# Squares of two chunks added on GpSimd in fp32 before TensorE sums them

**Profile.** The page is one execution under the profiler, slowest core; times in us unless marked ns, Lnnn a source line. Parts: engine busy times, 40 slices in busy tenths (PEclk is TensorE's granted clock), DMA queues, the critical chain, the costliest instruction groups (busy, mean ns, idle before and its releaser), DMA issues.

```text
span 3087.1 us, 47928 instructions; the slowest of 8 cores (3066.3 to 3087.1 us)
## 1 busy us (share of the span) xinstructions
PE 2750.1 (89%) x15832; PEld 1348.3 (44%) x15832; DVE 1619.1 (52%) x3070; ACT 860.9 (28%) x1699; POOL 428.8 (14%) x502
## 2 busy tenths in 40 slices
PE   2899999979996999999867999999678779999986
PEld 1344554434443455454423444454344434444443
DVE  2345444567885444444554555445666745464445
ACT  3411111242124311111344111114577654111123
POOL 1100000110001000000121100000677620000000
PEclk9789999989998999999988999999899989999998
DMA  9333312223422444132200536422200022122202
GB/s 192 92 50 60 55 23 47 42 35 57 74 42 54 74 70 69 31 60 35 42 14 7 96 57 101 67 47 35 53 3 15 9 34 42 21 42 42 42 14 103
DMA packets 39245, 158.06 MB, mean 51 GB/s; under 512 B 3616, under 2 KB 7328, under 8 KB 29344
## 3 DMA queue, kind: packets, MB, share of 16 engines
q0 software_dynamic: 24336, 127.12, 24.9%
q1 hardware_dynamic: 14672, 27.88, 3.1%
HBM read 272.52 MB, written 13.51 MB: 93 GB/s over the span
## 4 chain that ended last, share of the span: by engine, by line
PE 72%; DVE 8%; issue 7%; ACT 5%; POOL 4%; DMA 3%; DVEq 1%; ACTq 0%; POOLq 0%; SPq 0%
PE bk L752 48%; PE bk L787 19%; DVE TMPA L1079 2%; DVE X L1010 2%; PE bk L821 2%; DMA ring<-wffn 1%; PE bk L804 1%; POOL TMPA L1301 1%; ACT Hb L968 1%; ACT sq L956 1%; ACT adar L979 1%; POOL ab L1319 1%; DMA adar<-wada 1%; DVE TMPA L1211 1%; PE bk L887 1%
## 5 line engine op out<-in xcount | busy, mean ns | idle before, releaser
L752 PE MATMUL bk<-Hb,ring 128*128 128x512 bf16 (+2 forms) x8720 | 1805.6, 360 | 43.3 <-DVE TMPA L1211 14.0
L752 PEld LDWEIGHTS bk<-Hb,ring 128*128 128x128 bf16 x8720 | 825.2, 99 | 920.6 <-issue 146.0
L787 PE MATMUL bk<-ab,ring 128*128 128x512 bf16 (+2 forms) x3520 | 767.5, 358 | 32.1 <-DVE X L1010 16.7
L1109 DVE TENSOR_TENSOR ab<-sg,bk 128x512 bf16<-128x512 f32 (+2 forms) x440 | 273.4, 621 | 985.5 <-PE bk L752 872.4
L942 ACT ACTIVATE sg<-bk 128x512 f32<-128x512 f32 (+2 forms) x440 | 238.5, 542 | 1524.2 <-PE bk L752 1519.7
L1010 DVE SCALAR_TENSOR_TENSOR X<-bk,Gb,X 128x512 f32<-128x512 f32 x768 | 566.8, 749 | 127.9 <-PE bk L787 80.8
L787 PEld LDWEIGHTS bk<-ab,ring 128*128 128x128 bf16 x3520 | 327.8, 99 | 380.5 <-issue 81.5
L821 PE MATMUL bk<-sq,ONES 128*128 128x512 bf16 (+2 forms) x280 | 104.1, 408 | 162.8 <-ACT sq L956 127.7
L968 ACT ACTIVATE Hb<-TMPA,MODALL,Ab 128x512 bf16<-128x512 f32 (+1 forms) x256 | 188.0, 769 | 215.3 <-DVE TMPA L1079 208.4
L1286 POOL DMA_DIRECT2D adar<-wada x72 | 38.5, 535 | 1038.6 <-PE bk L752 780.0
L1079 DVE TENSOR_TENSOR TMPA<-X,rs 128x512 f32<-128x512 f32 (+1 forms) x240 | 162.7, 706 | 30.4 <-POOL ab L1319 14.1
(11 more groups left out here) (113 smaller groups left out, 1216.0 us busy)
## 6 DMA issues: line engine op xcount, KB each, us to landing
ring<-wffn POOLq DMA_DIRECT2D x60, 1024.0 KB, 16.2
adar<-wada POOLq DMA_DIRECT2D x74, 512.0 KB, 5.9
X<-xin SPq DMA_DIRECT2D x4, 2048.0 KB, 15.5
ring<-wconv POOLq DMA_DIRECT2D x8, 1024.0 KB, 12.7
y<-X SPq DMA_DIRECT2D x8, 1024.0 KB, 4.2
ring<-wffn POOLq DMA_DIRECT2D x12, 512.0 KB, 9.9
ring<-wada POOLq DMA_DIRECT2D x6, 512.0 KB, 16.7
adar<-rope SPq DMA_DIRECT2D x4, 512.0 KB, 4.1
```

Of the source, the lines that this page charges most:

```text
L752: ins = e.matmul(out, w(kk), mv(kk), start=kk == 0, stop=kk == 7)
L787: ins = e.matmul(b[:, :t.n], Wd[:, f, u.i * 128:(u.i + 1) * 128], AB[u.ab % 2][:, f, :t.n], start=f == 0, stop=f == F - 1)
L1109: e.tensor_tensor(out=AB[u.ab % 2][:, u.i, :t.n], in0=SG[u.sg % 2][:, :t.n], in1=bank("U", u.U)[:, :t.n], op=ALU.mult).then_inc(u_read, 1)
```

**Timings so far.**

| | before |
|---|---|
| median of 3 runs | 3074.25 us (3072.79 to 3075.64) |
| profiled execution, its own time | 3088.66 us |
| its span, slowest core (core 3) | 3087.1 us |
| spans of the eight cores | 3066.3 to 3087.1 us |
| mean granted TensorE clock by core | 0.950 to 0.960 of full |
| TensorE (PE) busy | 2750.1 us, 89% |
| VectorE (DVE) busy | 1619.1 us, 52% |
| ScalarE (ACT) busy | 860.9 us, 28% |
| GpSimd (POOL) busy | 428.8 us, 14% |
| chain that ended last | PE 72%, DVE 8%, issue 7%, ACT 5%, POOL 4% |

**Task.**

```python
def _rmsnorm(x, g):
    x32 = x.astype(jnp.float32)
    y = x32 * lax.rsqrt(jnp.mean(x32 * x32, axis=-1, keepdims=True) + EPS)
    return (y * g.astype(jnp.float32)).astype(x.dtype)
...
h = _modulate(_rmsnorm(x, p['norm_g'][layer, 0]), sh1, sc1)
x = x + 0.5 * g1[:, None, :] * _swiglu(h, p['w_ffn_gate'][layer, 0], p['w_ffn_up'][layer, 0], p['w_ffn_down'][layer, 0])
```

**Patch.** In the first norm (tiles 2 to 4), the norms after the first FFN and after the convolution (all tiles) and the K/V norm (tiles 1 to 3), ScalarE squares the odd chunk of a pair into an fp32 buffer, GpSimd squares the even one into another, GpSimd adds both into a bf16 square buffer, and one ones-matmul takes the pair. A sum comes in the order behind the next pair's units. The other tiles of the first and of the K/V norm go to ScalarE alone. The two fp32 buffers lie in the K/V storage, which grows by 60 bf16 columns.

```diff
 def span(u):
...
-            ... "sq": 0.6 * w, "rs": 2.6 + 1.2 * w, ...
+            ... "sq": 0.6 * w, "sp": 2.2 * w, "rs": 2.6 + 1.2 * w, ...
...
     def squares(nm, t):
+        paired = nm.sub == (0, 0) and t.ti > 1 or nm.sub in ((0, 1), (0, 2)) or nm.sub == "kv" and t.ti in (1, 2, 3)
         out = []
         for j in range(8):
-            out.append(Unit("sq", t, j, norm=nm))
-
-            out[-1].pool = nm.sub not in ((1, 2), "final") and (nm.sub != (0, 0) or t.ti > 1) and j % 2 == 0
-            if j:
-                out.append(Unit("nm", t, j - 1, norm=nm))
-        return out + [Unit("nm", t, 7, norm=nm)]
+            if paired and j % 2 == 1:
+                out.append(Unit("sq", t, j, norm=nm))
+                out.append(Unit("sp", t, j, norm=nm))
+                if j > 1:
+                    out.append(Unit("nm", t, j - 2, norm=nm))
+            elif not paired:
+                out.append(Unit("sq", t, j, norm=nm))
+                if j:
+                    out.append(Unit("nm", t, j - 1, norm=nm))
+        out.append(Unit("nm", t, 7, norm=nm))
+        for u in out:
+            u.paired, u.pool = paired, not paired and nm.sub not in ((0, 0), (1, 2), "final") and u.i % 2 == 0
+        return out
...
-        KV = sb("KV", [128, 9220], BF16)
+        KV = sb("KV", [128, 9280], BF16)
...
+        SF = [KVF[:, 3616 + 512 * i:4128 + 512 * i] for i in range(2)]
...
                 elif kind == "nm":
-                    if u.i == 0 and u.N >= 1:
+                    first = u.i == (1 if u.paired else 0)
+                    if first and u.N >= 1:
                         e.wait_ge(n_read, u.N)
                     e.wait_ge(*sq_of[u.no])
-                    e.matmul(..., start=u.i == 0, stop=u.i == 7).then_inc(sq_used, 1)
+                    e.matmul(..., start=first, stop=u.i == 7).then_inc(sq_used, 1)
...
+                elif kind == "sq" and u.paired:
+                    e.wait_ge(*u.x)
+                    if u.sp:
+                        e.wait_ge(sqp_full, u.sp)
+                    e.activation(out=SF[u.i % 2][:, :t.n], in_=X[:, u.i, t.c0:t.c0 + t.n], func=AF.Square).then_inc(sf_full, 1)
                 elif kind == "sq" and not u.pool:
...
                 elif kind == "rs":
-                    e.wait_ge(sq_used, 8 * (u.no + 1))
+                    e.wait_ge(sq_used, sums_end[u.no])
...
+                    if blk == 10:
+                        e.wait_ge(sqp_full, last_sp)
...
+                elif kind == "sp":
+                    e.wait_ge(*u.x)
+                    if u.sp_before:
+                        e.wait_ge(sqp_full, u.sp_before)
+                    xs = X[:, u.i - 1, t.c0:t.c0 + t.n]
+                    e.tensor_tensor(out=SF[0][:, :t.n], in0=xs, in1=xs, op=ALU.mult).then_inc(sf_own, 1)
+                    if u.no >= 2:
+                        e.wait_ge(sq_used, u.no - 1)
+                    e.wait_ge(sf_full, u.sf)
+                    e.wait_ge(sf_own, u.sp)
+                    e.tensor_tensor(out=SQ[u.no % 2][:, :t.n], in0=SF[0][:, :t.n], in1=SF[1][:, :t.n], op=ALU.add).then_inc(sqp_full, 1)
                 elif kind == "sq" and u.pool:
```

More of the change, by code:

```diff
@@ L73, in span @@
     return {"gu": 3.6 * w, "dn": 0.22 * f * w, "cina": 3.6 * w, "cinb": 1.8 * w, "co": 0.45 * w, "kk": 1.8 * w, "vv": 0.9,
-            "qq": 1.8 * w, "oo": 1.8 * w, "sq": 0.6 * w, "rs": 2.6 + 1.2 * w, "hh": 0.95 * w, "hs": 4.0, "yo": 0.75 * w, "ada": 0.5}.get(u.kind, 0.0)
+            "qq": 1.8 * w, "oo": 1.8 * w, "sq": 0.6 * w, "sp": 2.2 * w, "rs": 2.6 + 1.2 * w, "hh": 0.95 * w, "hs": 4.0, "yo": 0.75 * w, "ada": 0.5}.get(u.kind, 0.0)
 def spread(main, side, end=1.0):
@@ L472, in build @@
         sq_full, sqp_full, sq_used, rs_full = sem("sq_full"), sem("sqp_full"), sem("sq_used"), sem("rs_full")
+        sf_full, sf_own = sem("sf_full"), sem("sf_own")
         tmp_full, h_done, hs_done = sem("tmp_full"), sem("h_done"), sem("hs_done")
@@ L547, in build @@
         z_end, z_no = {}, {}
-        sq_of, n_sq_by = {}, [0, 0]
+        sq_of, n_sq_by, sums_end = {}, [0, 0], []
+        n_sf = n_sp = last_sp = n_nm = 0
         ab_md, mod_md = {}, {}
@@ L616, in build @@
             if u.kind == "sq":
-                if u.i == 0:
-                    sums_no[u.norm.no, ti] = n_sq // 8
+                u.x, u.sp = x_now[ti, u.i], last_sp
+                if u.paired:
+                    n_sf += 1
+                else:
+                    u.no = n_sq
+                    n_sq += 1
+                    n_sq_by[u.pool] += 1
+                    sq_of[u.no] = (sqp_full if u.pool else sq_full, n_sq_by[u.pool])
+            if u.kind == "sp":
+                n_sp += 1
+                u.x, u.sf, u.sp, u.sp_before = x_now[ti, u.i - 1], n_sf, n_sp, last_sp
                 u.no = n_sq
                 n_sq += 1
-                n_sq_by[u.pool] += 1
-                sq_of[u.no] = (sqp_full if u.pool else sq_full, n_sq_by[u.pool])
-                u.x = x_now[ti, u.i]
+                n_sq_by[1] += 1
+                last_sp = n_sq_by[1]
+                sq_of[u.no] = (sqp_full, last_sp)
             if u.kind == "nm":
-                u.N = sums_no[u.norm.no, ti]
-                u.no = 8 * u.N + u.i
+                u.N, u.no = len(sums_end), n_nm
+                n_nm += 1
+                if u.i == 7:
+                    sums_end.append(n_nm)
             if u.kind == "rs":
@@ L817, in _ @@
                 elif kind == "nm":
-                    if u.i == 0 and u.N >= 1:
+                    first = u.i == (1 if u.paired else 0)
+                    if first and u.N >= 1:
                         e.wait_ge(n_read, u.N)
                     e.wait_ge(*sq_of[u.no])
-                    e.matmul(bank("N", 0)[:, :t.n], ONES[:, :], SQ[u.no % 2][:, :t.n], start=u.i == 0, stop=u.i == 7).then_inc(sq_used, 1)
+                    e.matmul(bank("N", 0)[:, :t.n], ONES[:, :], SQ[u.no % 2][:, :t.n], start=first, stop=u.i == 7).then_inc(sq_used, 1)
                 elif kind == "kk":
```

**Effect.** Slower: a run takes 1.1% more time than it did.

| | before | after |
|---|---|---|
| median, same chip | 3074.25 us (3072.79 to 3075.64, 3 runs) | 3108.15 us (3104.65 to 3115.72, 4 runs) |
| ratio to before | 1 | 1.0114 (95%: 1.009 to 1.0138) |
| profiled execution / span of its slowest core | 3088.66 / 3087.1 us | 3108.9 / 3107.3 us |
| GpSimd busy, page | 428.8 us | 510.6 us |
| chain that ended last, GpSimd's share | 4% | 7% |

The kernel became slower by 1.1%, about 34 us. The run times in this document are medians of the executions in which neither die (four cores each) ran at a lowered clock; the others, as one of 3165.63 us of the kernel before, are left out. One correction to the description of the change: the two tiles of the K/V norm that are not paired (the 258-column one and tile 4) keep their old split between GpSimd and ScalarE, as the diff's `u.pool` line says; only in the first norm do the others go to ScalarE alone.

A forecast was written before the change was run, and what follows sets the result against it. TensorE, busy 89% of the span, was taken to bound the changed stages. Terms -12 (matmuls), -28 (waits) and +7 (new waits) gave about -33 us from 3074: 3041 us, range 3015 to 3066.

The forecast's parts named there:

- saved matmuls: In the changed norms, sixteen tiles lose four ones-sums each, 64 in all: about 12.4 us less TensorE time.
- saved waits: Norms after first FFN, convolution and of K/V: around half of TensorE's 57 us waiting for ScalarE before sums goes, 28 us.
- new waits: Last convolution steps and the short K/V step with the 258-column tile: sums will wait for GpSimd, 7 us added.
- The order's price for a pair: In the changed norms a pair is priced at 2.8 us in the order, so a burst holds about one sum.
- VectorE's and ScalarE's loads are off the path: Where the change acts, TensorE bounds the time; the loads of VectorE and ScalarE got no term in the sum.
- The way to slower: Sixteen tiles: GpSimd passes near 1.4 us, sums wait some 3 us more in each, about 3110 us; slower 0.08.

**Why the prediction was wrong.**

The forecast was 3041 us, from 12 us of saved matmuls, 28 us of saved waits and 7 us of new waits; the kernel took 3108 us. **The main cause: after the change the sums wait for two GpSimd passes chained to ScalarE's square, 2.6 us a pair, and TensorE waits with them.** With the same order and the same four sums a tile, but GpSimd's passes (and with them the squares of the even chunks) left out, the kernel took 3041.95 us; so the passes, with the waits that tie ScalarE to them, cost 66 us. That this time meets the forecast confirms nothing, because half of the squares are missing in it.

- **The new waits: this step failed.** The prediction set GpSimd's two passes of a pair, 8 us a tile, against a step of some 20 us, found that they fit, and put 7 us on the few places where they would not. In the four stretches of the kernel that hold the changed norms, on core 7, TensorE waited 127.8 us ahead of sums, and 83.0 us with GpSimd's passes left out: the passes cost 44.8 us of waits, not 7. It compared busy time with the length of a step, and a sum waits for the time from ScalarE's square to the end of the add. In one tile of the convolution's norm that was followed, the first sum starts 2.23 us after that square begins, against 0.75 without GpSimd; a pair takes 2.59 us from add to add, not 2.0, so the last sum waits 1.82 us instead of 0.22. Leaving GpSimd's squaring pass alone out (3066.47 us) gave back about 42 of the 66 us.
- **The saved matmuls (12 us): right in count, and given back.** In the same stretches TensorE's busy time stayed at 687 us with 64 matmuls fewer; without GpSimd's passes it was 672 us for the same matmuls. The longer waits are followed by a lower granted clock. Sixteen matmuls of 258 columns took 1.76 us in the run-up to an 8.88 us wait for GpSimd's add, at a granted clock of 1.00, and 3.44 us soon behind that wait, at 0.50: the 2.4 and the 1.2 GHz level. The Trainium skill's page "TensorE: Matmul & The Clock Gate", Part 1, says that the array runs at 1.2 GHz after idling and at 2.4 GHz when busy; the trace agrees with those two numbers. The two stretches after the change, core 7 (length, then busy time of TensorE, its weight loads, VectorE, ScalarE and GpSimd, granted clock, DMA share, GB/s; the count of 17 takes in the edge of a neighbouring matmul):

```profile
974.32:976.08 1.76, 1.76 (x17) 1.56 (x17) 0.75 (x1) 0.58 (x1) 0.39 (x1) 1.00 2.65 384
994.38:997.82 3.44, 3.44 (x17) 2.41 (x16) 0.75 (x1) 1.02 (x2) 3.15 (x3) 0.50 0.07 25
```

- **The saved waits (28 us): too large, and for another reason than the one given.** Before the change sums had waited 57 us for ScalarE in the norms after the first FFN, after the convolution and of K/V. The prediction read that as the cost of sums in a row over two buffers and expected half to go. With GpSimd's passes left out, 38.3 of 57.1 us were left on core 7, so a third went; with the passes in, waits for GpSimd took their place. Before the change they were mostly one wait a tile: in the convolution's norm 22.1 of the 25.9 us for ScalarE were four waits of 8.51, 7.53, 3.14 and 2.90 us, each in another tile. The average of 2.4 us over 18 places hid that. Three of these four, and ScalarE's work ahead of the longest (line 821 is the sum, 956 ScalarE's square, 951 its part of a convolution step, and 1164 VectorE's product that this part waits for):

```profile
918.90 0.72 ACT L951 ACTIVATE KV<-KV,VEC 128x512 f32<-128x512 f32 x1 [6.35 <-DVE KV L1164]
919.53 0.61 ACT L956 ACTIVATE sq<-X 128x512 bf16<-128x512 f32 x1
...
920.29 0.59 PE L821 MATMUL bk<-sq,ONES 128*128 128x512 bf16 x1 [8.51 <-ACT sq L956]
...
948.53 0.58 PE L821 MATMUL bk<-sq,ONES 128*128 128x512 bf16 x1 [7.53 <-ACT sq L956]
...
1001.94 0.59 PE L821 MATMUL bk<-sq,ONES 128*128 128x512 bf16 x2 [2.90 <-ACT sq L956]
```

  In the longest one ScalarE was not even busy: its square stood in its queue behind a convolution unit, which waited 6.35 us for VectorE's product. In the other three the square stands behind the previous tile's normed units, which take VectorE's products one by one. After the change GpSimd's add stands behind the same square. When GpSimd alone squared, outside ScalarE's queue, the waits for squares in that norm were 3.2 us, against 17.8 with ScalarE squaring the same chunks (both with the even squares left out). The Trainium skill's page "PSUM — Partial Sum Buffer", section "Engine vs sequencer instructions", says that ScalarE's queue is strictly first in, first out; the trace agrees, with a square standing behind a unit that could not start for 6.35 us.
- **The order's price for a pair** (2.8 us instead of 1.2) was expected to help, and it does with GpSimd in the chain: at the old price the kernel took 3132.83 us. With the old squares the same price cost 0.34% (3084.35 us). It is not the main cause.
- **"VectorE's and ScalarE's loads are off the path":** their shares of 52% and 28% of the span suggest it, their order does not bear it out. ScalarE's late squares stand behind units that wait for VectorE. And of the 31.6 us by which TensorE's idle time grew in the four stretches, 13.3 us are waits for the residual that VectorE writes. Much of that comes with the order: these waits were 8.6 us longer than before with GpSimd's passes left out, and 5.6 us with the old squares at the new price.
- **The way to slower that the prediction named** (a longer GpSimd chain, some 3 us more wait in each of the sixteen tiles, no wait saved, about 3110 us) is close to what came about. That its 3110 us lies so near 3108 is in part luck. A GpSimd pass took mostly 1.04 us for the square and 1.26 for the add, not 1.4; TensorE's idle time grew by 2 us a tile (31.6 over 16 tiles), not 3; and the saved matmuls, which it counted as 12 us, gave nothing. It should have carried far more than 0.08.

About 4 us of the loss came behind the last changed norm and are not explained.

**What to carry to other kernels.**

Halving the work of the bottleneck engine pays only if what feeds it is not later: count the time from the last input's arrival to the consumer's start, not the helper's busy time, and count it at the first and at the last item of each group. Before a wait's total is divided among its places, look at the longest: here one wait of up to 8.5 us a tile had another cause than many of 0.2 to 0.7 us, an in-order queue, of which fewer sums took away only a third. Then ask what the unit ahead in that queue waits for; here it was a third engine. A helper that needed nothing from the busy engine's queue (GpSimd squaring alone, 3031.6 us with half the squares left out) did better here than one that was chained to it (GpSimd adding alone, 3066.47 us, with the even chunks added unsquared).

**What was not expected of the hardware.**

- GpSimd's pass over 512 fp32 columns took mostly 1.04 us for the square (both inputs the same tile), 1.26 us for the add of the two fp32 buffers, and 1.09 us when it added the residual's chunk to one such buffer. So two different inputs alone do not make the 1.26 us; what does is open. The recorded 1.04 + 1.26 us of a pair are 2.59 us from start to start, 0.29 us more. The Trainium skill's page "Perfetto Trace Analysis", section "GPSIMD Engine Instruction", says to time GpSimd by the spacing of starts and not by recorded durations; the trace agrees, by that 0.29 us.
- 48.9 us less idle time in the four stages brought a further 14.9 us of faster matmuls with it, by the comparison with GpSimd's passes left out.
- VectorE's own 923 instructions in the four stages took 462.4 us without GpSimd's passes, 471.2 us before the change and 476.3 us after it, while GpSimd was busy 60.7, 125.5 and 207.1 us. The runs show that the two rise together, not why.
